# Low parts of 15 weight units: from VectorE, one instruction each, to GpSimd, four instructions each

## The chip, the cores and the metric

The kernel runs on one core of one Trainium2 chip. The metric is the device time of one launch in microseconds (us), from three timed runs of each kernel, and one further execution of each is profiled by the hardware. A core has TensorE (PE in the profile, with its weight loads as PEld), VectorE (DVE), ScalarE (ACT), GpSimd (POOL) and SyncE (SP, which here only starts transfers). They run side by side, each in the order of its own queue, and wait for one another through semaphores. SBUF is the on-chip memory, PSUM the memory into which TensorE writes.

## The reference

Two transformer blocks run over 512 tokens of width 1024. The first block normalizes its input, projects it with `w_in`, and feeds two branches: a dilated window attention and an RWKV-7 time mix with 16 heads of 64. The branches are gated, projected, added, and followed by a feed-forward layer. The second block is pooling, windowed attention and another feed-forward layer. The part that matters here is the time mix, a recurrence over the tokens:

```python
def step(state, inp):
    r_t, w_t, k_t, v_t, kk_t, a_t = inp
    sa = jnp.einsum('bhij,bhj->bhi', state, -kk_t)
    state = (state * w_t[:, :, None, :]
             + sa[..., None] * (kk_t * a_t)[:, :, None, :]
             + v_t[..., None] * k_t[:, :, None, :])
    y_t = jnp.einsum('bhij,bhj->bhi', state, r_t)
    return state, y_t
```

## The kernel before

**Weights.** All weight matrices arrive as 2048-column units of 1 MB (128 partitions of 2048 fp32 numbers). A ring of three slots holds them. For every unit, SP loads `w_raw`; ScalarE copies it to a rounded high part `w_hi` (`hi`, L1326); one engine subtracts to get the low part `w_lo = w_raw - w_hi`; and TensorE multiplies with high and low parts, three matmuls for each product (L616 to L618, in a helper). A slot is loaded again once TensorE has finished with its unit. The low part is made by GpSimd for 111 units (L607) and by VectorE for the 15 units 17 to 31 (L2245), which are those split during the RWKV steps. `low_part` tells TensorE which semaphore counts a unit's low part: `lo_ready` for GpSimd, `lo_dve` for VectorE.

**The RWKV steps.** The 16 heads are worked in 8 pairs, and the 512 tokens in 4 chunks of 128. Ten steps, p = -2 to 7, form a software pipeline: step p does the recurrence of pair p, the chunk inverse of pair p+1, and the preparation of pair p+2. The instruction order of every engine in a step is written out by hand. TensorE has few matmuls of its own in a step, and between them it does the projections of later weights, in "halves" of a unit (L616 to L618); how many go into each gap is a table (`SLOTS3` and so on). Three halves belong to a step, called first, middle and last, so a step uses one and a half units.

**Where the low parts stand.** When a unit's turn has come, ScalarE makes its high part at a place in the step given by hand. For seven units (20, 22, 23, 25, 26, 28, 29) that place is early in a step, for three (21, 24, 27) it is near the end of one, behind the half called middle, and units 17 to 19, 30 and 31 stand in steps -2, -1 and 7. VectorE makes the low part with `weights_behind`: for the seven units just behind the first level of the chunk inverse (L2358), and for units 21, 24 and 27 at that same place of the next step.

**Names of VectorE's work.** `tinv` and `tinv_t` (L2358 and, at the end of the inverse, L2373) are the inverse and its transpose, made from SBUF tiles `inverse` or `level` and masks `sides` and `consts`; the first `tinv` of a step reads PSUM. L2356 copies blocks from PSUM under a mask. `grams(b, t)` (L2394) copies the products of chunk t from PSUM; TensorE's next gram matmuls (L1140) wait for it. `normed` (L2417, L2418) finishes the output of pair p from SBUF tiles.

Of the kernel before, what the change touches and what calls it, by code (L numbers as in the profile page):

```python
# [12 lines left out]
ALU = mybir.AluOpType  # L13
# [8 lines left out]
UNIT = 2048  # L22
# [23 lines left out]
RING = 3  # L46
# [34 lines left out]
UNIT0, USE0, UNITS, USES = {}, {}, {}, {}  # L81
# [130 lines left out]
def build(nc, x, wpack, lora_wa, lora_g, params, rel_bias, post_gains, sink, ctab, btab, icount, out):  # L212
# [8 lines left out]
    with ExitStack() as ctx:  # L221
# [9 lines left out]
        def fixed(name, shape, dt=F32):  # L231
            return place(name, shape, dt)[0]
# [12 lines left out]
        def sem(name):  # L245
            return ctx.enter_context(nc.semaphore(name))
# [10 lines left out]
        raw = fixed("w_raw", [P, RING, UNIT])  # L257
        Wl = place("w_lo", [P, RING, UNIT], F32R, at=top[0] - 4 * RING * UNIT)[0]
        Wh = fixed("w_hi", [P, RING, UNIT], F32R)
# [120 lines left out]
            sem(n) for n in ("ident_in", "consts_in", "params_in", "rel_in", "bucket_in"))  # L380
        x_in = [sem(f"x_in{t}") for t in range(NT)]
        unit_in = [sem(f"unit_in{r}") for r in range(RING)]
        hi_ready, lo_ready, lo_dve = sem("hi_ready"), sem("lo_ready"), sem("lo_dve")
        pair_full = sem("pair_full")
        half_done = sem("half_done")
        row_full = sem("row_full")
# [73 lines left out]
            return unit_in[n % RING], 16 * sum(1 + split_load(m) for m in range(n % RING, n + 1, RING))  # L460


        DVE_LO0, DVE_LO1 = UNIT0["gate1_first"], UNIT0["rwkvb"] + 1

        def low_part(n):

            if n < DVE_LO0:
                return lo_ready, n + 1
            if n < DVE_LO1:
                return lo_dve, n - DVE_LO0 + 1  # L470
            return lo_ready, n + 1 - (DVE_LO1 - DVE_LO0)


        def half_taken(n):
# [9 lines left out]
        def unit_behind(n):  # L484

            return UNIT0["lora"] + n // 2 + 2
# [16 lines left out]
        def f32(ap):  # L503
            return ap.bitcast(F32)

        def bank(b, n=512):
            return ps[:, b, 0:n]
# [19 lines left out]
        for hp in range(2):  # L527
            for j in range(NT):
# [11 lines left out]
                for b in range(b0, 4):  # L540
                    for e in range(2):
                        ch = slice((2 * hp + e) * HD, (2 * hp + e + 1) * HD)
                        v = V1[:, j - 1 + b, ch] if b < 2 else VC[:, b - 2, j, ch]
# [5 lines left out]
        for j in range(Q_HEADS2 // 2):  # L549
            for qt in range(NT):  # L550
# [4 lines left out]
                n = (hi - lo) * P  # L555
                pairs2.append(dict(
                    n=n, j=j, rows=rows, bias=AD[:, x0:x0 + n], out=O2[:, j, qt * P:(qt + 1) * P],
                    q=[Q2[rows[h], j, qt * P:(qt + 1) * P] for h in range(2)],
# [39 lines left out]
        @block.gpsimd  # L598
        def _(pool):


            for n in range(N_UNITS):
                if DVE_LO0 <= n < DVE_LO1:
                    continue
                slot = n % RING
                pool.wait_ge(hi_ready, n + 1)
                nc.gpsimd.tensor_tensor(Wl[:, slot, :], raw[:, slot, :], f32(Wh[:, slot, :]),  # L607
                                        ALU.subtract).then_inc(lo_ready, 1)

        @block.tensor  # L610
        def _(pe):
# [1404 lines left out]
        def _(dve):  # L2016
            order = Order(dve, dve_order)
            v = nc.vector
# [202 lines left out]
            def cast4(ap):  # L2221

                return ap.unsqueeze(1).to_broadcast([P, NT, P])
# [11 lines left out]
            def inc(ins, name):  # L2235
                ins.then_inc(rs[name], 1)

            def weights_behind(n, piece=None):

                if n is not None and n % 2 and unit_behind(n) >= DVE_LO0:  # L2240
                    unit = unit_behind(n)
                    slot = unit % RING
                    dve.wait_ge(hi_ready, unit + 1)
                    c = slice(UNIT) if piece is None else slice(piece * UNIT // 2, (piece + 1) * UNIT // 2)
                    ins = v.tensor_tensor(Wl[:, slot, c], raw[:, slot, c], f32(Wh[:, slot, c]), ALU.subtract)  # L2245
                    if piece != 0:
                        ins.then_inc(lo_dve, 1)

            def parts(c):
                return (RKV[:, c % 2, j, :] for j in range(3))  # L2250

# [169 lines left out]
            def step(p):  # L2421

                a, b, c = p, p + 1, p + 2
                has_a, has_b, has_c = 0 <= a, 0 <= b < PAIRS, c < PAIRS
                first, middle, _ = STEP_HALVES[p]
                before = STEP_HALVES[p - 1][1] if p > -1 else None
                last = STEP_HALVES[p - 1][2] if p > -2 else None
                if has_b:
                    inverse_grams(b)
                shift_half(last)  # L2430
                if has_a:
                    state(a, 0)
                if has_b:
                    level_t(b, 1, 0)
                    level_t(b, 1, 1)
                if p == 7:
                    dve.wait_ge(split_hi, 1)
                    v.tensor_tensor(OAl[:], OAT[:], f32(OAh[:]), ALU.subtract).then_inc(split_lo, 1)
                    output_lo(0)
                weights_behind(before)  # L2440
                if p < 7:
                    weights_behind(last)
                if 0 <= p < 7:
                    weights_behind(first)
                if p == -2:
                    dve.wait_ge(sides_in, 16)
                    order(v.tensor_scalar(Z[:], cast4(ident), -1.0, None, ALU.mult))
                if has_b:
                    level_t(b, 2, 0)
                    level_t(b, 2, 1)  # L2450
                if has_a:
                    state(a, 1)
                if has_c:
                    decay_sums(c)
                if p == -1:
                    level_t(b, 3, 0)
                if has_c:
                    key_scale(c)
                if p == 7:
                    weights_behind(last)  # L2460
                shift_half(first)
                if has_b and p != -1:
                    level_t(b, 3, 0)
                if has_a:
                    state(a, 2)
                if p == 7:
                    weights_behind(middle)
                    output_lo(1)
                    output_lo(2)
                if has_b:  # L2470
                    level_t(b, 3, 1)
                if has_c:
                    key_root(c)
                if has_b:
                    head_grams(b, 0)
                    head_grams(b, 1)
                    level_t(b, 4, 0)
                    level_t(b, 4, 1)
                if has_c:
                    bonus_terms(c)  # L2480
                    decay_args(c)
                    if p != 5:
                        key_norm(c)
                if not has_a:
                    weights_behind(first)
                if has_b:
                    level_t(b, 5, 0)
                if has_c:
                    if p == 5:
                        key_norm(c)  # L2490
                    rates(c)
                if has_b:
                    level_t(b, 5, 1)
                if has_c:
                    queries(c)
                if p == -2:
                    for h in range(2):
                        order(v.memset(GM[h][:], 0.0))
                if p < 7:
                    shift_half(middle)  # L2500
                if has_b:
                    level_t(b, 6, 0)
                if p == -2:
                    weights_behind(middle)
                if p == 7:
                    output_lo(3)
                if has_b:
                    grams(b, 0)
                if has_a:
                    norm_root(a)  # L2510
                if has_b:
                    level_t(b, 6, 1)
                    grams(b, 1)
                if has_a and p < 7:
                    normed_first(a)
                if has_b:
                    head_inverses(b, 0)
                if p == 7:
                    branch_gate(0)
                    branch_gate(1)  # L2520
                if p == 7:
                    normed_first(a)
                if has_a:
                    normed(a)
                if has_b:
                    grams(b, 2)
                    head_inverses(b, 1)
                    centred_values(b)
                    grams(b, 3)
                if has_c:  # L2530
                    bonus(c)
                    rate_keys(c)
                if has_b:
                    refine_t(b)
                if has_c:
                    keys(c)
# [86 lines left out]
            for i, it in enumerate(pairs2):  # L2623
                st, n = 16 + 8 * (i % 2), it["n"]
# [4 lines left out]
                for h in range(2):  # L2629
                    ins = v.scalar_tensor_tensor(LG[:, h, 1:n + 1], it["bias"], it["slopes"][h], bank(4 + h, n),  # L2630
                                                 ALU.mult, ALU.add)
# [13 lines left out]
            for u in range(2):  # L2645
                d = USE0["group"] + u
                dve.wait_ge(split_hi, 2 + len(OR_PARTS) + u)
                for c in range(2):
                    g = 2 * u + c
                    last = v.scalar_tensor_tensor(YPl[:, g, :], bank(2 * (d % 2) + c), pcol("pool_scale", g),  # L2650
                                                  f32(YPh[:, g, :]), ALU.mult, ALU.subtract)
# [103 lines left out]
```

## Time and profile before

| | |
|---|---|
| time, median of 3 runs | 1813.86 us (1811.67 to 1813.9) |
| the profiled execution: its own time, its span | 1814.15 us, 1812.3 us |
| mean granted TensorE clock | 0.989 |
| busy share of the span: PE, PEld, DVE, ACT, POOL | 97%, 80%, 47%, 40%, 28% |
| low parts on POOL, on DVE | 111, 15 |
| RWKV steps -2 to 7 in the span | about 238 to 700 us |

The span runs from the first instruction to the last; 1.85 us of the execution's time lie around it. Busy shares are averages over stages with different limits. In a row of the timeline the first number is the start in us from the beginning of the span, the second the duration in us; then come the engine, the line of the kernel, the operation, the tile written and the tiles read, the shapes and how many instructions the row joins. Brackets give the idle time of that engine ahead of the row and what ended it.

### The profile page before, as it was taken

How to read it: one execution, taken by the hardware profiler on the slowest of the kernel's cores; microseconds unless marked ns; L12 is line 12 of the kernel's file. 1: busy time of each engine (PE TensorE's matmuls, PEld its weight loads, DVE VectorE, ACT ScalarE, POOL GpSimd, SP SyncE). 2: the span in 40 equal slices, each digit the busy share in tenths (PEclk: the TensorE clock that was granted, in tenths of full speed). 3: DMA queues.
4: the chain of work that ended last, by engine and by line, in shares of the span. 5: the costliest groups of instructions: out<-in, count | busy, mean ns of one | idle time of the engine just before them, and what ended most of it. 6: DMA issues, size and time to landing. Idle time of an engine off the chain costs nothing.

```text
span 1812.3 us, 22240 instructions
## 1 busy us (share of the span) xinstructions
PE 1755.4 (97%) x9406; PEld 1446.2 (80%) x9406; DVE 846.5 (47%) x1220; ACT 728.9 (40%) x1093; POOL 514.2 (28%) x115
## 2 busy tenths in 40 slices
PE   7999998999999999999999999999999999999997
PEld 6897777888877788878888888787778888888886
DVE  2015248898989963351123443608755411123343
ACT  5234364555556543252223222525662422222222
POOL 3432310000000002524444444333234354444442
PEclk9999998999999999999999999999999999999999
DMA  4431240001100133422222222221122222222221
GB/s 174 167 133 49 86 151 27 25 27 38 40 27 24 30 111 140 146 98 93 93 93 93 104 105 93 98 99 57 63 91 93 105 93 93 93 99 110 93 93 70
DMA packets 55158, 159.46 MB, mean 88 GB/s; under 512 B 3439, under 2 KB 33007, under 8 KB 40340
## 3 DMA queue, kind: packets, MB, share of 16 engines
q1 hardware_dynamic: 42620, 135.80, 21.4%
q10 hardware_dynamic: 12440, 22.24, 3.5%
q8 instruction: 75, 1.23, 0.3%
q14 instruction: 23, 0.19, 0.0%
HBM read 150.41 MB, written 9.19 MB: 88 GB/s over the span
## 4 chain that ended last, share of the span: by engine, by line
PE 83%; DVE 9%; ACT 4%; issue 2%; POOL 1%; DMA 1%; ACTq 0%; DVEq 0%
PE ps L616 24%; PE ps L618 23%; PE ps L617 23%; PE ps L1062 2%; POOL w_lo L607 1%; PE ps L1050 1%; ACT w_hi L1326 1%; PE ps L1140 1%; DVE x_res L2052 1%; PE ps L979 1%; DVE inverse L2356 1%; PE ps L1104 1%; DVE ht_lo L2035 1%; PE ps L1070 1%; PE ps L791 1%
## 5 line engine op out<-in xcount | busy, mean ns | idle before, releaser
L607 POOL TENSOR_TENSOR w_lo<-w_raw,w_hi 128x2048 fp32r<-128x2048 f32 x111 | 514.0, 4631 | 1268.0 <-ACT w_hi L1326 1268.0
L616 PE MATMUL ps<-ht_hi,w_hi 128*128 128x512 f32 (+1 forms) x1304 | 523.8, 402 | 14.5 <-DVE ht_lo L2035 4.7
L618 PE MATMUL ps<-ht_hi,w_lo 128*128 128x512 f32 (+1 forms) x1304 | 500.0, 383 | 0.0
L617 PE MATMUL ps<-ht_lo,w_hi 128*128 128x512 f32 (+1 forms) x1304 | 499.4, 383 | 0.0
L1326 ACT ACTIVATE w_hi<-w_raw 128x2048 fp32r<-128x2048 f32 x126 | 241.3, 1916 | 460.7 <-PE ps L618 408.9
L616 PEld LDWEIGHTS ps<-ht_hi,w_hi 128*128 128x128 f32 x1304 | 249.0, 191 | 75.6 <-issue 21.6
L618 PEld LDWEIGHTS ps<-ht_hi,w_lo 128*128 128x128 f32 x1304 | 248.7, 191 | 48.6
L617 PEld LDWEIGHTS ps<-ht_lo,w_hi 128*128 128x128 f32 x1304 | 249.6, 191 | 39.6 <-issue 1.7
L2572 DVE TENSOR_TENSOR hid_lo<-hidden,hid_hi 128x1024 fp32r<-128x1024 f32 x27 | 129.3, 4788 | 149.1 <-ACT hid_hi L1857 149.1
L616 PE MATMUL ps<-w_hi,hid_hi 128*128 128x512 f32 x432 | 168.3, 389 | 0.0
L618 PE MATMUL ps<-w_hi,hid_lo 128*128 128x512 f32 x432 | 168.1, 389 | 0.0
L617 PE MATMUL ps<-w_lo,hid_hi 128*128 128x512 f32 x432 | 168.0, 389 | 0.0
L618 PEld LDWEIGHTS ps<-w_hi,hid_lo 128*128 128x128 f32 x432 | 81.1, 188 | 16.9
L617 PEld LDWEIGHTS ps<-w_lo,hid_hi 128*128 128x128 f32 x432 | 81.1, 188 | 16.8
L616 PEld LDWEIGHTS ps<-w_hi,hid_hi 128*128 128x128 f32 x432 | 81.1, 188 | 16.7
L616 PE MATMUL ps<-w_hi,ht_hi 128*128 128x512 f32 (+2 forms) x256 | 86.2, 337 | 0.9 <-DVE ht_lo L2547 0.9
L618 PE MATMUL ps<-w_hi,ht_lo 128*128 128x512 f32 (+2 forms) x256 | 85.8, 335 | 0.0
L617 PE MATMUL ps<-w_lo,ht_hi 128*128 128x512 f32 (+2 forms) x256 | 85.8, 335 | 0.0
L2581 DVE TENSOR_TENSOR hidden<-ps,gate_act 128x1024 f32<-128x1024 f32 x16 | 19.6, 1224 | 132.7 <-ACT gate_act L1896 132.7
L2356 DVE COPY_PREDICATED inverse<-consts,ps 128x512 f32<-128x512 int32 x80 | 58.2, 728 | 34.9 <-PE ps L1062 32.1
L1896 ACT ACTIVATE gate_act<-ps 128x1024 f32<-128x1024 f32 x16 | 16.5, 1029 | 123.0 <-PE ps L618 123.0
L2668 DVE TENSOR_TENSOR hidden<-ps,hidden 128x1024 f32<-128x1024 f32 x11 | 13.5, 1224 | 96.0 <-PE ps L618 96.0
(326 smaller groups left out, 2372.2 us busy)
## 6 DMA issues: line engine op xcount, KB each, us to landing
w_raw<-in_wpack SPq DMA_DIRECT2D x114, 1024.0 KB, 4.8
w_raw<-in_wpack SPq DMA_DIRECT2D x24, 512.0 KB, 5.2
x_res<-in_x SPq DMA_DIRECT2D x4, 512.0 KB, 6.4
gate_back<-gate_dram ACTq DMA_DIRECT2D x2, 1024.0 KB, 7.1
gate<-gate_dram ACTq DMA_DIRECT2D x1, 2048.0 KB, 8.3
x_res<-in_x ACTq DMA_DIRECT2D x1, 2048.0 KB, 7.8
out_x<-y_tok ACTq DMA_DIRECT2D x4, 512.0 KB, 4.0
bias_skewed_dram<-bias_rows_dram ACTq DMA_DIRECT2D x1, 1792.0 KB, 10.8
```

Source lines behind the costliest of these rows:

```text
L607: nc.gpsimd.tensor_tensor(Wl[:, slot, :], raw[:, slot, :], f32(Wh[:, slot, :]), ALU.subtract).then_inc(lo_ready, 1)
L616: mm(dst, wh, ah, start=first, stop=False)
L617: mm(dst, wh, al, start=False, stop=False)
L618: return mm(dst, wl, ah, start=False, stop=last)
L791: last = mm(bank(4 + h, it["n"]), it["q"][h], it["k"][h], start=True, stop=True)
L979: last = mm(dst[:, 2 * t:2 * t + 2], src[:, tok(t)], root_cols(ones_head), start=True, stop=True)
L1050: last = mm(ps[:, 5, tok(t)], Mb[:, t, :], Tb[0][:, t, :], start=True, stop=True)
L1062: last = mm(ps[:, (4, 6)[k], tok(t)], (tt, x)[k], (x, tt)[k], start=True, stop=True)
L1326: actf(Wh[:, n % RING, :], raw[:, n % RING, :], ACT.Copy).then_inc(hi_ready, 1)
L2356: order(v.copy_predicated(Wf[k][:], blocks(lv - 1), src))
L2572: v.tensor_tensor(HIl[:, 2 * g:2 * g + 2, :], HID[:, 2 * g:2 * g + 2, :], f32(HIh[:, g % RING, :, :]), ALU.subtract).then_inc(hid_lo, 1)
L2581: v.tensor_tensor(HID[:, 2 * u:2 * u + 2, :], ps[:, 2 * (d % 2):2 * (d % 2) + 2, :], SG[:], ALU.mult).then_inc(pair_taken[d % 2], 1)
```

## The change

GpSimd makes all low parts, in the order of the units, with one semaphore `lo_ready`. For units 17 to 31 it does so in four instructions of 512 columns each; only the last one counts the semaphore up. `weights_behind` and all calls of it leave VectorE's program; ScalarE's program, which has a function of that name too, stays as it is.

```diff
-        DVE_LO0, DVE_LO1 = UNIT0["gate1_first"], UNIT0["rwkvb"] + 1
+        FINE_LO0, FINE_LO1 = UNIT0["gate1_first"], UNIT0["rwkvb"] + 1
 
         def low_part(n):
 
-            if n < DVE_LO0:
-                return lo_ready, n + 1
-            if n < DVE_LO1:
-                return lo_dve, n - DVE_LO0 + 1
-            return lo_ready, n + 1 - (DVE_LO1 - DVE_LO0)
+            return lo_ready, n + 1
...
             for n in range(N_UNITS):
-                if DVE_LO0 <= n < DVE_LO1:
-                    continue
                 slot = n % RING
                 pool.wait_ge(hi_ready, n + 1)
-                nc.gpsimd.tensor_tensor(Wl[:, slot, :], raw[:, slot, :], f32(Wh[:, slot, :]),
-                                        ALU.subtract).then_inc(lo_ready, 1)
+                parts = 4 if FINE_LO0 <= n < FINE_LO1 else 1
+                for q in range(parts):
+                    c = slice(q * UNIT // parts, (q + 1) * UNIT // parts)
+                    last = nc.gpsimd.tensor_tensor(Wl[:, slot, c], raw[:, slot, c], f32(Wh[:, slot, c]), ALU.subtract)
+                last.then_inc(lo_ready, 1)
...
-            def weights_behind(n, piece=None):
-
-                if n is not None and n % 2 and unit_behind(n) >= DVE_LO0:
-                    unit = unit_behind(n)
-                    slot = unit % RING
-                    dve.wait_ge(hi_ready, unit + 1)
-                    c = slice(UNIT) if piece is None else slice(piece * UNIT // 2, (piece + 1) * UNIT // 2)
-                    ins = v.tensor_tensor(Wl[:, slot, c], raw[:, slot, c], f32(Wh[:, slot, c]), ALU.subtract)
-                    if piece != 0:
-                        ins.then_inc(lo_dve, 1)
...
-                weights_behind(before)
-                if p < 7:
-                    weights_behind(last)
-                if 0 <= p < 7:
-                    weights_behind(first)
...
-                if p == 7:
-                    weights_behind(last)
...
-                    weights_behind(middle)
...
-                if not has_a:
-                    weights_behind(first)
...
-                if p == -2:
-                    weights_behind(middle)
```

## Rows read from the trace of the kernel before

**Rows 1.** Busy time by engine in a stretch (PE, PEld, DVE, ACT, POOL; clock): step 1.

```profile
366.20:418.00 51.80, 50.87 (x353) 41.77 (x353) 47.17 (x84) 29.33 (x51) 0.00 (x0) 1.00 0.10 26
```

**Rows 2.** TensorE's waits in the steps: total us, times, longest us.

```profile
PE ps L1140 <- DVE gram L2394: 1.7, 7, 0.3
```

**Rows 3.** Low parts by engine: duration in ns, least/median/most, first and last start.

```profile
L2245 DVE TENSOR_TENSOR w_lo<-w_raw,w_hi x15: 2280/2283/2293, 246.4 to 683.3; 128x2048 fp32r<-128x2048 f32 x15
...
L607 POOL TENSOR_TENSOR w_lo<-w_raw,w_hi x111: 4519/4605/5373, 11.7 to 1777.1; 128x2048 fp32r<-128x2048 f32 x111
```

**Rows 4.** Timeline of DVE behind two low parts, early in step 1.

```profile
370.76 4.48 DVE L2245 TENSOR_TENSOR w_lo<-w_raw,w_hi 128x2048 fp32r<-128x2048 f32 x2
376.50 0.74 DVE L2356 COPY_PREDICATED inverse<-consts,ps 128x512 f32<-128x512 int32 x1 [1.26 <-PE ps L1062]
```

**Rows 5.** Timeline of POOL and DVE around a low part on POOL, after the steps.

```profile
774.89 4.61 POOL L607 TENSOR_TENSOR w_lo<-w_raw,w_hi 128x2048 fp32r<-128x2048 f32 x1 [6.45 <-ACT w_hi L1326]
...
775.95 1.23 DVE L2046 TENSOR_TENSOR y_tok<-ps,gains 128x1024 f32<-128x1024 f32 x1 [24.87 <-ACT y_tok L1331]
...
777.41 3.18 DVE L2052 SCALAR_TENSOR_TENSOR x_res<-y_tok,stat,x_res 128x1024 f32<-128x1024 f32 x1
```

**Rows 6.** Costliest groups of the page: busy us, mean ns, idle before them.

```profile
L2572 DVE TENSOR_TENSOR hid_lo<-hidden,hid_hi 128x1024 fp32r<-128x1024 f32 x27 | 129.3, 4788 | 149.1 <-ACT hid_hi L1857 149.1
```

**Rows 7.** Timeline of DVE and POOL in the first attention.

```profile
144.93 6.47 DVE L2172 TENSOR_SCALAR logits_low<-logits_low,factors 128x256 f32<-128x256 f32 x8
...
146.39 4.60 POOL L607 TENSOR_TENSOR w_lo<-w_raw,w_hi 128x2048 fp32r<-128x2048 f32 x1 [15.71 <-ACT w_hi L1326]
```

**Rows 8.** Timeline of ACT and DVE late in step 0, around unit 21.

```profile
352.05 1.90 ACT L1326 ACTIVATE w_hi<-w_raw 128x2048 fp32r<-128x2048 f32 x1
...
354.64 0.69 DVE L2373 TENSOR_TENSOR tinv<-inverse,sides 128x512 fp32r<-128x512 f32 x1 [0.67 <-ACT inverse L1620]
...
356.76 0.75 DVE L2418 SCALAR_TENSOR_TENSOR rwkv_out<-rwkv_out,params_sb,rwkv_gate 128x512 f32<-128x512 f32 x1
...
358.04 0.58 DVE L2394 COPY_PREDICATED gram<-consts,ps 128x384 f32<-128x384 int32 x1
```

**Rows 9.** Timeline of PE in the same stretch.

```profile
357.89 1.95 PE L1070 MATMUL ps<-tinv,gram_inv 128*128 128x128 f32 x16
359.76 0.70 PE L1140 MATMUL ps<-ra,kb 64*128 64x256 f32 x4
```

**Rows 10.** Timeline of ACT, DVE and PE early in step 1, around unit 22.

```profile
367.00 1.90 ACT L1326 ACTIVATE w_hi<-w_raw 128x2048 fp32r<-128x2048 f32 x1
...
370.16 0.68 DVE L2358 TENSOR_TENSOR tinv_t<-level,sides 128x512 fp32r<-128x512 f32 x1
...
370.99 0.63 ACT L1612 ACTIVATE level<-gram_inv 128x512 fp32r<-128x512 f32 x1
...
372.98 0.53 PE L1050 MATMUL ps<-tinv,level 128*128 128x128 f32 x3
```

**Rows 11.** Timeline of PE, the same place of step -1.

```profile
270.18 0.47 PE L1050 MATMUL ps<-tinv,level 128*128 128x128 f32 x1 [0.48 <-ACT level L1612]
```

**Rows 12.** Timeline of PE, three instructions that ended an idle time.

```profile
286.98 0.45 PE L1062 MATMUL ps<-xinv,tinv_t 128*128 128x128 f32 x1 [2.89 <-DVE tinv_t L2358]
...
794.56 0.43 PE L616 MATMUL ps<-ht_hi,w_hi 128*128 128x256 f32 x1 [2.22 <-DVE ht_lo L2035]
...
1349.89 0.47 PE L616 MATMUL ps<-yp_hi,w_hi 128*128 128x512 f32 x1 [1.53 <-DVE yp_lo L2650]
```

**Rows 13.** Busy time and clock in stretches behind these three.

```profile
286.10:292.93 6.83, 5.95 (x23) 5.40 (x24) 6.55 (x13) 0.86 (x3) 0.00 (x0) 0.50 0.00 0
...
794.69:798.10 3.41, 3.41 (x17) 3.41 (x18) 3.34 (x6) 0.81 (x3) 0.00 (x0) 0.50 1.01 428
...
1349.90:1354.00 4.10, 4.10 (x18) 3.36 (x19) 1.62 (x3) 3.56 (x2) 2.27 (x1) 1.00 0.58 240
```

**Rows 14.** Timeline of POOL, two low parts back to back.

```profile
751.70 9.18 POOL L607 TENSOR_TENSOR w_lo<-w_raw,w_hi 128x2048 fp32r<-128x2048 f32 x2 [9.38 <-ACT w_hi L1326]
```

More of the change, by code:

```diff
@@ L382, in build @@
         unit_in = [sem(f"unit_in{r}") for r in range(RING)]
-        hi_ready, lo_ready, lo_dve = sem("hi_ready"), sem("lo_ready"), sem("lo_dve")
+        hi_ready, lo_ready = sem("hi_ready"), sem("lo_ready")
         pair_full = sem("pair_full")
```

## Prediction

> **What bounds the kernel now.** I read the busy times by stretch first. In step 1, which stands for the steps 0 to 4, TensorE is busy for 50.87 of 51.80 us, VectorE for 47.17, and GpSimd does nothing [rows 1]. So TensorE is the bound, with VectorE close behind it, and a delay on VectorE shows in the time once it passes the slack ahead of the TensorE instruction that needs it. Second, the waits: over all steps the wait of the gram matmuls for VectorE's copies adds up to 1.7 us in 7 pieces [rows 2], so the hand-written order leaves almost nothing to win there, but is tight. Third, the timeline around the 15 low parts. Each takes VectorE 2.28 us, against 4.6 us on GpSimd [rows 3]. They stand where VectorE has nothing better to do: behind the two in step 1 it still waits 1.26 us for TensorE [rows 4].
>
> **What is removed.** 15 instructions of 2.283 us, 34.2 us of VectorE [rows 3]. I price this gain at nothing, because the work that follows them waits for TensorE anyway: without the two low parts of step 1 the wait would be 4.48 + 1.26 = 5.74 us instead of 1.26, and L2356 would start at 376.50 all the same [rows 4].
>
> **What is added, and whom it holds up.** 60 instructions on GpSimd, whose queue is empty in the steps; it issues no transfer, and SP's loads wait for TensorE's use of the slot as before. ScalarE makes the high parts at the same places. A quarter of 4.605 us is 1.15 us [rows 3]; I take that, between 1.0 and 1.3 us as a fixed part of an instruction may come out. A whole unit is then ready some 4.6 to 7 us after its high part. For units 21, 24 and 27 that is earlier than today, since VectorE makes them only in the next step (370.76 us for unit 21, whose high part is there at 352.05 + 1.90 = 353.95 us) [rows 4, 8]. For the others it is at most a few us later, and they are due half a step on or more, so TensorE doesn't wait for them.
>
> The cost is on VectorE. While GpSimd runs a low part, a VectorE instruction that reads PSUM passes (L2046, 1.23 us), but one that reads two SBUF tiles stands until GpSimd is done: L2052 began at 777.41 and ended at 780.59 us, 1.09 us behind the end of GpSimd's at 779.50 [rows 5]. The 27 `hid_lo` of 128x1024 take 4.79 us each in the same way [rows 6], where 1.23 us is the price of that shape without a block. A running VectorE chain doesn't keep GpSimd out: eight `logits_low` had begun at 144.93, GpSimd started at 146.39 and took its usual 4.60, and the eight took 6.47 us together [rows 7]. So I let the two engines take turns, one quarter, one VectorE instruction, and so on, in the order in which they ask.
>
> *Units 21, 24, 27, late in steps 0, 2 and 4.* GpSimd starts unit 21 at 354.00. From 354.64 on VectorE has four instructions in a row that read SBUF alone: L2373 twice, L2417, L2418, the last due at 356.76 [rows 8]. Turn by turn: quarter 354.00 to 355.15; L2373 to 355.84; quarter to 356.99; L2373 to 357.68; quarter to 358.83; L2417 (0.74 us) to 359.57; quarter to 360.72. L2418 starts at 360.72 instead of 356.76: 3.96 us late. Behind it stand the copies L2394 of chunk 2, which end at 358.04 + 0.58 = 358.62 [rows 8], and TensorE's next gram matmuls, L1140, start at 359.76 [rows 9]. The slack is 1.14 us, less about 0.05 us for the signal: 1.1 us. Ahead of it L1070 at 357.89 needs the first L2373, which now ends at 355.84, in time. TensorE is late by 3.96 - 1.1 = 2.86 us. With quarters of 1.0 or 1.3 us it would be 2.3 or 3.4 us. As everything later in the queue moves along, none of it comes back. Three units: 8.6 us.
>
> *What a stall of that length does to the clock.* After TensorE had stood for 2.89 us (ahead of 286.98) and 2.22 us (794.56), the granted clock was 0.5, that is 1.2 instead of 2.4 GHz, for 6.83 and 3.41 us; after 1.53 us (1349.89) it stayed at 1.00 [rows 12, 13]. So I expect a stretch of 1.2 GHz behind each of the three stalls. At half the clock a busy stretch of 3.41 us loses 1.7 us, one of 6.83 us 3.4 us. I take 1.7, as the stretch at 794.69 has TensorE busy throughout, as it is in these steps, while the longer one has further idle time. Three times: 5.1 us; bounds 0 and 10.2.
>
> *Units 20, 22, 23, 25, 26, 28, 29, early in a step.* The high part of unit 22 is ready at 368.90, `tinv_t` (L2358, two SBUF tiles) asks at 370.16, 1.26 us later [rows 10], just as the second quarter begins; VectorE has no such instruction for some 6 us after it [rows 4]. It waits 0 to 1.15 us. ScalarE's `level` needs it, and TensorE takes that at 372.98, where it was ready at 370.99 + 0.63 = 371.62 [rows 10]: 1.36 us of slack. Cost nothing, as long as `tinv_t` waits for one quarter alone.
>
> *Units 17 to 19, 30, 31.* In step -1 TensorE already waits 0.48 us for `level` [rows 11], so unit 19 costs what `tinv_t` waits, 0 to 1.15 us; unit 17 meets a short root instruction, with the same bounds less some slack. I take 0.5 us for each. Units 18, 30 and 31 fall into idle stretches of VectorE.
>
> The sum: 8.6 + 5.1 + 1.0 - 0 = 14.7 us on the profiled 1814.15, so 1828.9. That execution lies 0.3 us above the median of the runs, 1813.86, from which I forecast 1828.6. Bounds of the same case: three stalls of 2.3 us without a clock loss give 1821; three of 3.4 us with 3.4 us of clock loss and 2.3 us for units 17 and 19 give 1837.
>
> The turns rest on who gets the memory port between two quarters. The Trainium skill, "SBUF — State Buffer", section "Who interferes with whom", says that whoever issues first holds the shared ports for its whole instruction and the other is blocked fully; the blocked L2052 agrees [rows 5], and by that rule a quarter is what has to be waited for, and the sum stands.
>
> **Rivals.** *A, GpSimd doesn't let go between quarters.* Two whole low parts ran back to back in 9.18 us, without a gap [rows 14], and nothing waited on VectorE then, so the trace doesn't say whether the next quarter or the waiting instruction goes first. If the quarter does, the first blocked instruction waits up to 4.6 us. Units 21, 24, 27 still cost 2.86 us each, for the same four quarters lie ahead of L2418. But `tinv_t` early in a step would start at 368.95 + 4.6 = 373.55 instead of 370.16, 3.4 us late, 2.0 us beyond its slack, in seven steps: 14 us. Units 17 and 19 would cost about 3 us each. That is 8.6 + 5.1 + 14 + 6 = 33.7 us, and up to 12 us of clock more: 1848 to 1860 us, about 1852. Against it speaks that VectorE went on at once when a low part ended [rows 5].
>
> The Trainium skill, "GPSIMD Engine Reference", section "Instruction dispatch", states that a core of GpSimd begins its share of the next instruction as soon as its share of this one is done, without waiting for the other cores. That speaks for rival A: the quarters would run as one instruction; no row here shows it.
>
> *B, VectorE's chain goes first.* If GpSimd's next quarter has to wait until a VectorE chain leaves a gap, L2373 waits 0.51 us for the first quarter, the rest of the chain follows 0.5 us late, and the slack of 1.1 us swallows it. Then the time stays, 1814 to 1816, about 1815: not slower. What decides is whether the first L2417 passes ahead of the third quarter: two quarters within the chain, 0.51 + 1.11 = 1.6 us, would still cost 0.5 us each time. The eight `logits_low` speak against it [rows 7].
>
> *C, faster.* The freed 34.2 us count where TensorE waits for VectorE. The longest such wait of the steps is the 2.89 us in step -1, with 6.83 us of half clock behind it [rows 12, 13]. Were VectorE 0.7 us earlier there, the idle time would be shorter than the 2.22 us seen ahead of a slow stretch, and 0.7 + 3.4 = 4.1 us would be won: 1810 us. But VectorE waits for TensorE between its low part of that step and this place.
>
> **How the numbers follow.** Turns (my forecast) 0.62, own range 1821 to 1837; A 0.15; B 0.17; C 0.06. Leaving out A and C, 0.21 in all, the range would end at B's 1814; I let it begin at 1812 to take in the spread of the runs, and end at 1838. About 0.2% (3.6 us) is what a measurement of this kernel can tell from no change: slower 0.62 + 0.15 = 0.77 and 0.01 of B, so 0.78; the same 0.16; faster 0.06.
>
> **What would show it.** In the profile after: L2358 and L2373 with two SBUF tiles lengthened to at most some 1.9 us (right), to 4 or 5 us (A), or hardly (B); in steps 0, 2 and 4 a wait of L1140 for `gram` L2394 near 2.9 us, and a clock of 0.5 behind it; no wait of L1050 for `level` in steps 0 to 6; no wait of L616 to L618 for `w_lo`. I am wrong if the quarters cost much more than 1.15 us each, if the three stalls pass without a fall of the clock, or if other VectorE instructions hold GpSimd up so long that TensorE waits for a low part.

## The result, and the profile after

The changed kernel takes 1823.62 us, the median of 4 runs (1822.38 to 1825.13), against 1813.01 us of the kernel before in the same comparison (4 runs, 1811.67 to 1813.9). The ratio is 1.0062 [1.0047, 1.0076]: slower by 8.5 to 13.8 us. The forecast was 1828.6 us, slower, in a range of 1812 to 1838. The profiled execution took 1824.3 us.

Read first the page's busy times. Against the kernel before (846.5 us on VectorE, 514.2 us on GpSimd), VectorE gave up its low parts and GpSimd took them; TensorE has no less to do than before, so the freed time can count only where a wait of TensorE becomes shorter.

```profile
PE 1757.8 (96%) x9406; PEld 1446.9 (79%) x9406; DVE 828.6 (45%) x1205; ACT 728.7 (40%) x1093; POOL 598.5 (33%) x175
```

The same stretch of step 1 as in [rows 1], 2.6 us later now, shows this at work. TensorE is busy for 50.90 us where it was 50.87, VectorE for 42.77 where it was 47.17, GpSimd for 5.49 where it was 0.00. The stretch is 51.80 us long as before: nothing is won in it, and nothing lost.

```profile
368.78:420.58 51.80, 50.90 (x356) 41.76 (x352) 42.77 (x82) 29.36 (x51) 5.49 (x4) 1.00 0.09 25
```

Then TensorE's waits in the steps (total us, times, longest us). The wait for `gram` was 1.7 us in 7 pieces with 0.3 us as the longest [rows 2]; it is 8.3 us in 10 pieces now, three of them of 2.2 us. That is 6.6 us more. The waits for `level`, `tinv` and `tinv_t` are those of before, and unit 17 brought one small new wait, of L982 for `norm_sq`. (Line numbers of the changed kernel are 3 lower on TensorE, GpSimd and ScalarE, and 14 lower on VectorE in most places: L1140 is L1137, L2373 is L2359.)

```profile
PE ps L1137 <- DVE gram L2380: 8.3, 10, 2.2
PE ps L1059 <- DVE tinv_t L2344: 3.2, 2, 2.9
...
PE ps L1039 <- DVE level L2330: 2.7, 2, 2.3
PE ps L1047 <- DVE tinv L2344: 2.0, 4, 0.9
...
PE ps L982 <- ACT norm_sq L1563: 0.3, 1, 0.3
```

Where the three pieces come from is in the timelines of the four engines around unit 21, late in step 0 (start us, us, engine, line, operation, tiles; in brackets the idle time before it and what ended it).

```profile
350.84 1.91 ACT L1323 ACTIVATE w_hi<-w_raw 128x2048 fp32r<-128x2048 f32 x1
...
352.82 1.27 POOL L604 TENSOR_TENSOR w_lo<-w_raw,w_hi 128x512 fp32r<-128x512 f32 x1 [31.36 <-ACT w_hi L1323]
354.06 3.42 POOL L604 TENSOR_TENSOR w_lo<-w_raw,w_hi 128x512 fp32r<-128x512 f32 x2
355.75 3.40 POOL L604 TENSOR_TENSOR w_lo<-w_raw,w_hi 128x512 fp32r<-128x512 f32 x2
...
353.43 1.22 DVE L2359 TENSOR_TENSOR tinv<-inverse,sides 128x512 fp32r<-128x512 f32 x1 [0.68 <-ACT inverse L1617]
354.68 1.66 DVE L2359 TENSOR_TENSOR tinv<-inverse,consts 128x512 fp32r<-128x512 f32 x1
356.26 1.76 DVE L2403 SCALAR_TENSOR_TENSOR rwkv_out<-rwkv_out,params_sb,bonus 128x512 f32<-128x512 f32 x1
358.06 1.64 DVE L2404 SCALAR_TENSOR_TENSOR rwkv_out<-rwkv_out,params_sb,rwkv_gate 128x512 f32<-128x512 f32 x1
359.74 0.58 DVE L2380 COPY_PREDICATED gram<-consts,ps 128x384 f32<-128x384 int32 x1
...
360.22 0.57 DVE L2380 COPY_PREDICATED gram<-consts,ps 128x384 f32<-128x384 int32 x1
...
356.80 1.84 PE L1067 MATMUL ps<-tinv,gram_inv 128*128 128x128 f32 x15
360.84 0.49 PE L1137 MATMUL ps<-ra,kb 64*128 64x256 f32 x2 [2.20 <-DVE gram L2380]
```

The turns are plain to see. The quarters start at 352.82, 354.06, 355.75 and 357.44 (357.48, where the row of two that began at 354.06 ends, less an overlap of 0.04) and the last ends at 355.75 + 3.40 = 359.15. The four VectorE instructions, 0.69 to 0.75 us long before [rows 8], take 1.22, 1.66, 1.76 and 1.64 us, each ending soon after a quarter has ended. TensorE's L1067 started 1.09 us earlier than in the execution of before (356.80 against 357.89, [rows 9]; its slow stretches in step -1 were shorter), and L1137 started 1.08 us later (360.84 against 359.76): this one place costs 2.17 us. Counted from the matmul right ahead of each stall, the places of units 21, 24 and 27 cost 2.27, 2.26 and 2.26 us.

Early in step 1, unit 22 does no harm. `tinv_t` starts at 372.92, as the first quarter ends (371.73 + 1.28 = 373.01), and lasts 0.68 us as before [rows 10]. TensorE's L1047 follows its work without a wait. VectorE idles for 5.67 us behind it, where it idled for 1.26 us behind its two low parts [rows 4]: this is the freed time, spent waiting for TensorE.

```profile
371.73 5.49 POOL L604 TENSOR_TENSOR w_lo<-w_raw,w_hi 128x512 fp32r<-128x512 f32 x4 [12.58 <-ACT w_hi L1323]
...
372.92 0.68 DVE L2344 TENSOR_TENSOR tinv_t<-level,sides 128x512 fp32r<-128x512 f32 x1
379.27 0.74 DVE L2342 COPY_PREDICATED inverse<-consts,ps 128x512 f32<-128x512 int32 x1 [5.67 <-PE ps L1059]
...
375.75 0.64 PE L1047 MATMUL ps<-tinv,level 128*128 128x128 f32 x4
```

Unit 19, in step -1, does no harm either. `tinv_t` is lengthened by 0.07 us, and TensorE is as late behind its L1047 (1.76 us) as ahead of it (1.77 us).

```profile
270.42 0.75 DVE L2344 TENSOR_TENSOR tinv_t<-level,sides 128x512 fp32r<-128x512 f32 x1
```

The clock behind the three stalls, as in [rows 13] (busy times by engine, then the granted clock). It fell to 0.50, that is 1.2 instead of 2.4 GHz, behind the first two, 1.65 us after the end of the first stall and at the end of the second, and stayed at 1.00 behind the third.

```profile
362.49:365.90 3.41, 3.41 (x12) 2.37 (x11) 3.32 (x8) 1.57 (x3) 0.00 (x0) 0.50 0.06 16
468.30:471.71 3.41, 3.31 (x12) 2.62 (x13) 3.34 (x8) 1.85 (x3) 0.00 (x0) 0.50 0.00 0
575.80:579.20 3.40, 3.40 (x22) 2.62 (x22) 3.33 (x7) 2.42 (x4) 0.00 (x0) 1.00 0.00 0
```

The two falls cost 1.7 and 1.5 us, by the starts of TensorE's instructions in both traces. In step -1 the stretches at 0.50 were shorter than before, although the idle times ahead of them were the same (2.89 us ahead of L1059, as in [rows 12]): 6.83 and 3.41 us in place of 10.24 and 6.83 us. That gave 3.0 us back. Ahead of the steps it was the other way: the slow stretch near 153 us is longer than before, with no changed instruction ahead of it. The rows are the one of after, then the one of before.

```profile
150.87:161.11 10.24, 8.22 (x23) 6.83 (x24) 7.42 (x17) 2.65 (x9) 0.76 (x1) 0.50 0.01 2
152.98:159.81 6.83, 6.83 (x21) 5.69 (x21) 4.79 (x13) 2.65 (x9) 0.00 (x0) 0.50 0.01 2
```

So the 10.0 us by which TensorE's last stages run later are, one after the other along the trace: 1.26 us ahead of the first changed instruction, 0.5 us at unit 17, nothing at unit 19, 3.0 us won by the clock in step -1, 2.27 + 2.26 + 2.26 = 6.8 us in the three stalls, some 3.3 us from the clock and the work close behind two of them, and 1.1 us behind the steps.

### The profile page after: what moved, and what is told of

The parts are those of the page before. It is cut to its first block, busy times and chain, and to the rows that moved or that the text cites. A ratio compares the mean times of both kernels' runs of the same rounds, so it can differ in the third digit from the quotient of the medians.

```text
span 1822.5 us, 22285 instructions
## 1 busy us (share of the span) xinstructions
PE 1757.8 (96%) x9406; PEld 1446.9 (79%) x9406; DVE 828.6 (45%) x1205; ACT 728.7 (40%) x1093; POOL 598.5 (33%) x175
## 4 chain that ended last, share of the span: by engine, by line
PE 81%; DVE 11%; ACT 4%; issue 2%; POOL 1%; DMA 1%; ACTq 0%; DVEq 0%
PE ps L613 24%; PE ps L614 23%; PE ps L615 23%; PE ps L1059 2%; ACT w_hi L1323 1%; PE ps L1047 1%; DVE x_res L2049 1%; POOL w_lo L604 1%; PE ps L976 1%; DVE inverse L2342 1%; DVE ht_lo L2032 1%; DVE tinv L2359 1%; PE ps L1101 1%; PE ps L788 1%; PE ps L813 1%
## 5 line engine op out<-in xcount | busy, mean ns | idle before, releaser
L604 POOL TENSOR_TENSOR w_lo<-w_raw,w_hi 128x2048 fp32r<-128x2048 f32 (+1 forms) x171 | 598.3, 3510 | 1193.9 <-ACT w_hi L1323 1193.8
```

The costliest lines, as they stand in the source:

```text
L604: last = nc.gpsimd.tensor_tensor(Wl[:, slot, c], raw[:, slot, c], f32(Wh[:, slot, c]), ALU.subtract)
```

## The experiments

The theory T was the one of the prediction: GpSimd's quarters and VectorE's SBUF instructions take turns, and the loss sits in units 21, 24 and 27, where four such instructions stand in a row ahead of the `gram` copies. The rivals, named in each expectation, put the loss elsewhere or the cause into something else.

**Three units back on VectorE.** All of the change but units 21, 24 and 27, which VectorE makes again at their old places.

```diff
+        ON_DVE = (21, 24, 27)
...
             for n in range(N_UNITS):
+                if n in ON_DVE:
+                    continue
...
+                if n is not None and n % 2 and unit_behind(n) in ON_DVE:
```

> The changed kernel, but units 21, 24 and 27 have their low parts from VectorE again, at the places of before; the other twelve stay on GpSimd in quarters. Theory T (the loss comes from these three units alone, whose quarters take turns with four SBUF-only instructions of VectorE ahead of the gram copies, 2.2 us each, and from the clock behind these stalls): the waits of the gram matmuls for VectorE fall back from 8.3 us to about 1.7, no clock fall in steps 0 to 4, and the time is that of before plus 0.6 us for units 17 and 19, about 1813.6 us. Rival R (the loss is spread over all GpSimd work beside VectorE, in proportion to the units moved): 12 of 15 units keep 0.8 of the 10.6 us, about 1821.5 us.

Measured: 1815.51 us (12 runs, 1809.42 to 1817.28), ratio to the kernel before 1.0009 [0.9998, 1.0019]. The wait for `gram` is again what it was in [rows 2], and the one of unit 17 is left. Two of TensorE's waits:

```profile
PE ps L1141 <- DVE gram L2395: 1.7, 7, 0.3
PE ps L986 <- ACT norm_sq L1567: 0.3, 1, 0.3
```

By that interval the twelve other units together cost no more than 1.9 per mille (3.4 us). The medians alone lie 4.1 us apart (1811.43 us for the kernel before in this comparison), as the times of both kernels spread over some 7 us. The trace is sharper: TensorE is 0.10 us late ahead of unit 17 and 0.34 us late behind step 4. That 27.4 us less work on VectorE (12 times 2.283 us) leaves the time where it was shows that the freed time is worth nothing.

**These three alone on GpSimd.** The opposite: the kernel before, with only units 21, 24 and 27 moved, in quarters.

```diff
+        ON_DVE = [n for n in range(FINE_LO0, FINE_LO1) if n not in (21, 24, 27)]
...
-                if DVE_LO0 <= n < DVE_LO1:
+                if n in ON_DVE:
                     continue
...
+                parts = 4 if FINE_LO0 <= n < FINE_LO1 else 1
```

> The kernel before, but units 21, 24 and 27 have their low parts from GpSimd, in quarters, behind their high parts; the other twelve stay on VectorE. Theory T: three stalls of the gram matmuls of 2.2 us, 6.6 us, and 1.5 us of half clock behind none to all three of them, together 6.6 to 11.1 us: about 1822 us, nearly the whole loss of the change. Rival R: 3 of 15 units bring 0.2 of the 10.6 us, about 1815 us.

Measured: 1819.85 us (5 runs, 1819.05 to 1822.19), ratio 1.0042 [1.003, 1.0054], or 7.6 us. Its trace has the three stalls in TensorE's waits, and no fall of the clock behind any; shown are the first stall and the 7 us around it, at a granted clock of 1.00.

```profile
PE ps L1141 <- DVE gram L2395: 8.4, 10, 2.2
```

TensorE's timeline at the first stall:

```profile
361.44 0.70 PE L1141 MATMUL ps<-ra,kb 64*128 64x256 f32 x4 [2.23 <-DVE gram L2395]
```

Busy times and clock around it:

```profile
359.20:366.20 7.00, 4.77 (x28) 3.76 (x28) 6.89 (x14) 4.87 (x7) 0.55 (x1) 1.00 0.06 19
```

Against the trace of before, each stall makes TensorE later by 2.26 to 2.30 us, and hardly anything else does. So three units carry 0.42% of the 0.62%, with the first experiment's 0.09% beside it; the intervals cover the rest.

**The same work later.** The changed kernel, but GpSimd starts units 21, 24 and 27 only when VectorE has made `kb`, the last tile that it makes for that step, which lies behind the four instructions and the `gram` copies.

```diff
                 pool.wait_ge(hi_ready, n + 1)
+                if n in (21, 24, 27):
+                    pool.wait_ge(rs["kb_ready"], {21: 3, 24: 5, 27: 7}[n])
```

> The changed kernel with one more wait: GpSimd starts units 21, 24 and 27 only when VectorE has finished its chain of that step (the last instruction of its step, which writes kb), some 12 us later. The same instructions run. Theory T: the turns with the four SBUF-only instructions are gone; what is left is at most one quarter, 0.2 to 1.1 us, ahead of the level instruction of the next step, three times, and 0.6 us for units 17 and 19: 1814.5 to 1817 us, no wait of the gram matmuls over 0.4 us, no clock fall in steps 0 to 4. Rival R (all GpSimd work beside VectorE costs): as the changed kernel, about 1823 us.

Measured: 1815.4 us (12 runs, 1811.85 to 1820.32), ratio 1.0015 [1.0003, 1.0028]. The three stalls are gone. In their place TensorE waits 0.43 us three times for `level`, which now meets a quarter (1.03 us instead of 0.69), and the clock fell once, for 3.4 us, behind an idle time of only 0.43 us. TensorE's waits:

```profile
PE ps L1041 <- DVE level L2332: 4.0, 5, 2.3
...
PE ps L1139 <- DVE gram L2382: 1.7, 7, 0.3
```

GpSimd and VectorE in step 1, by the timeline:

```profile
367.81 5.45 POOL L606 TENSOR_TENSOR w_lo<-w_raw,w_hi 128x512 fp32r<-128x512 f32 x4 [43.09 <-DVE kb L2303]
...
369.84 1.03 DVE L2332 TENSOR_TENSOR level<-gram_inv,consts 128x512 fp32r<-128x512 f32 x1
```

Busy times and clock of the fall:

```profile
475.80:479.20 3.40, 3.40 (x9) 2.62 (x10) 1.95 (x3) 1.97 (x4) 3.40 (x4) 0.50 0.00 0
```

It is the place of the work, not the work on GpSimd, that costs the 2.2 us.

**Eight pieces instead of four.** By the turns a shorter piece makes VectorE's wait per turn shorter.

```diff
-                parts = 4 if FINE_LO0 <= n < FINE_LO1 else 1
+                parts = 8 if FINE_LO0 <= n < FINE_LO1 else 1
```

> The changed kernel with eight instructions of 256 columns for each of the 15 units instead of four of 512. Theory T (one turn costs one piece of GpSimd's work, so half the piece is half the wait of each of the four instructions): the chain of four is late by some 1.6 us instead of 3.4, the stall ahead of the gram matmuls is 0.5 to 1.0 us instead of 2.2 and no clock fall follows: 1815 to 1817 us. Rival Q (what counts is the whole of GpSimd's work on a unit, as all of it comes ahead of the chain's end): stalls of 2.2 us or more, as 60 more instructions only add fixed parts, about 1824 us or more.

Measured: 1816.07 us (11 runs, 1814.67 to 1818.28), ratio 1.0024 [1.0016, 1.0033]. VectorE's three later instructions of the chain take 1.11, 1.21 and 1.10 us, some 0.55 us less than beside quarters, and the first is not lengthened. The four take 4.10 us instead of 6.27, so they are 1.2 us late against the kernel before, hardly more than the slack of 1.1 us. The stall is gone; a remainder of 0.5 to 1.0 us had been expected. TensorE's waits:

```profile
PE ps L1039 <- DVE level L2330: 4.0, 5, 2.3
...
PE ps L1137 <- DVE gram L2380: 1.7, 7, 0.3
```

VectorE's timeline late in step 0, ahead of the same `gram` copies:

```profile
357.28 1.11 DVE L2359 TENSOR_TENSOR tinv<-inverse,consts 128x512 fp32r<-128x512 f32 x1
358.32 1.21 DVE L2403 SCALAR_TENSOR_TENSOR rwkv_out<-rwkv_out,params_sb,bonus 128x512 f32<-128x512 f32 x1
359.56 1.10 DVE L2404 SCALAR_TENSOR_TENSOR rwkv_out<-rwkv_out,params_sb,rwkv_gate 128x512 f32<-128x512 f32 x1
```

GpSimd's eight pieces now last until two `tinv_t` behind the copies, which take 0.83 and 1.10 us instead of 0.67 and 0.69. The delay of the queue comes out at `level` of the next step (0.43 us, three times), which itself takes its usual 0.69 us. A smaller piece moves the loss, and leaves it smaller, but not at zero.

**One piece.** All 15 units on GpSimd, whole: rival A's case made real.

```diff
-                parts = 4 if FINE_LO0 <= n < FINE_LO1 else 1
+                parts = 1
```

> The changed kernel with one GpSimd instruction of 2048 columns for each of the 15 units instead of four of 512. Theory T (a blocked VectorE instruction waits for the GpSimd instruction that runs, so its length is the price): units 21, 24 and 27 stall the gram matmuls by 2.5 to 3 us each, 8.4 us; in the seven units early in a step, which cost nothing in quarters because the inverse's transpose slips in between two of them, it now waits some 3.4 us, 2.0 us beyond its slack, 14 us; units 17 and 19 cost 3 us each: 28 us and up to 10 us of half clock, 1840 to 1850 us. Rival R (the cost goes by GpSimd's work, whatever its pieces): as the changed kernel or a little less, 1820 to 1823 us.

Measured: 1852.58 us (4 runs, 1847.46 to 1860.76), ratio 1.022 [1.0189, 1.0251], some 2.6 us above the range of T. Early in a step `tinv_t` now takes 3.95 us instead of 0.68, ScalarE's `level` comes late, and TensorE stands for some 1.6 us; late in a step L2359 takes 4.50 us. Behind the 1.64 us shown here the clock fell, as behind five of the six idle times near 1.6 us in this kernel: the stretches at 0.50 without the run's last add up to 58.0 us, against 34.1 us in the kernel before. TensorE's waits:

```profile
PE ps L1047 <- ACT level L1609: 14.7, 8, 2.7
PE ps L1137 <- DVE gram L2380: 5.2, 10, 1.2
PE ps L1067 <- DVE tinv L2359: 3.7, 3, 1.2
```

VectorE, GpSimd and TensorE late in step 0 and early in step 1, by the timeline:

```profile
361.76 4.50 DVE L2359 TENSOR_TENSOR tinv<-inverse,sides 128x512 fp32r<-128x512 f32 x1 [0.68 <-ACT inverse L1617]
...
378.80 4.58 POOL L604 TENSOR_TENSOR w_lo<-w_raw,w_hi 128x2048 fp32r<-128x2048 f32 x1 [13.09 <-ACT w_hi L1323]
379.97 3.95 DVE L2344 TENSOR_TENSOR tinv_t<-level,sides 128x512 fp32r<-128x512 f32 x1
384.69 0.55 PE L1047 MATMUL ps<-tinv,level 128*128 128x128 f32 x3 [1.64 <-ACT level L1609]
```

Busy times and clock behind it:

```profile
385.60:389.00 3.40, 3.40 (x10) 1.25 (x9) 0.00 (x0) 0.91 (x3) 0.00 (x0) 0.50 0.00 0
```

The split into quarters is thus worth some 29 us, and it works because VectorE gets in between two quarters. It does so in the seven early units, whose waits for `level` are 1.6 to 2.7 us here and none with quarters. Late in a step it wins little: a whole unit costs the chain of four 1.24 and 1.15 us of waits ahead of L1067 and L1137, about the 2.2 us of four quarters.

**The copies first.** The changed kernel, with VectorE's `gram` copies of chunk 2 ahead of L2403 and L2404 in its order.

```diff
+                if has_b:
+                    grams(b, 2)
                 if has_a:
                     normed(a)
                 if has_b:
-                    grams(b, 2)
                     head_inverses(b, 1)
```

> The changed kernel, but VectorE copies the grams of chunk 2 ahead of the two instructions that finish the output of a pair, in every step. Theory T (TensorE stalls because these copies stand behind four blocked instructions): with two blocked ones ahead the copies come in time and the 2.2 us stall of the gram matmuls in steps 0, 2 and 4 goes; the blocked rest shows later in the step, ahead of the bonus matmul, the refinement or the next inverse grams, with 0.3 to 1.3 us in all for each: 1815 to 1818 us. Rival P (the stall comes from the amount of blocked VectorE work, wherever the copies stand): the 2.2 us turn up undiminished at the next instruction that waits, 1821 to 1823 us.

Measured: 1820.24 us (10 runs, 1807.32 to 1822.29, the widest spread of all), ratio 1.0029 [1.0009, 1.0049]. The `gram` wait is back at 1.7 us, so the stall hung on the two instructions ahead of the copies. But the delay of the queue comes out behind them: 0.43 to 0.45 us ahead of L1032 for `kb` and 0.43 us ahead of L1039 for `level`, 0.87 us of waits per unit; with smaller delays TensorE is 1.3 to 1.4 us later for each unit. The median lies above T's 1815 to 1818 us and below P's 1821: the waits moved as T says, the time was missed. In the profiled execution TensorE was 2.68 us late before any changed instruction, with a slow stretch of 10.24 us near 153 us again. TensorE's waits:

```profile
PE ps L1039 <- DVE level L2330: 4.0, 5, 2.3
...
PE ps L1137 <- DVE gram L2380: 1.7, 7, 0.3
PE ps L1032 <- DVE kb L2297: 1.7, 5, 0.4
```

**The changed kernel once more.** One more execution, for the clock behind the three stalls.

> The changed kernel once more, for the clock. Theory C (a stall of 2.2 us leads to a stretch at 1.2 GHz): the same three stalls of 2.2 us, and a fall of the clock behind each. Rival (the fall hangs on more than the stall's length): the three stalls are the same, and the number of falls behind them differs from the two of the first profile or stands at other steps.

Measured: 1822.91 us. The stalls are there again, 2.22, 2.23 and 2.23 us, and behind none of them did the clock fall. The first, by TensorE's timeline:

```profile
363.88 0.70 PE L1137 MATMUL ps<-ra,kb 64*128 64x256 f32 x4 [2.22 <-DVE gram L2380]
```

Busy times and clock behind the three:

```profile
363.90:367.30 3.40, 3.40 (x22) 2.64 (x23) 3.33 (x7) 2.43 (x4) 0.00 (x0) 1.00 0.00 0
469.70:473.10 3.40, 3.40 (x22) 2.62 (x23) 3.33 (x7) 2.41 (x4) 0.00 (x0) 1.00 0.00 0
575.60:579.00 3.40, 3.40 (x22) 2.63 (x23) 3.33 (x7) 2.42 (x4) 0.00 (x0) 1.00 0.00 0
```

In this execution the account is simple: TensorE is later than in the trace of before by 1.56 us ahead of unit 17, 0.47 us at unit 17, and by 2.29, 2.29 and 2.30 us in the stalls, less 0.2 us in step -1: 8.7 us, and the same behind the steps. No version of these is faster than the kernel before.

## Why the prediction was right in direction and 5 us too high

- **TensorE is the bound, and the freed VectorE time is worth nothing: right.** VectorE's idle time behind unit 22's `tinv_t` grew to 5.67 us, and twelve moved units leave the time within 0.19% of before.
- **The turns: right.** Each blocked instruction waits for one quarter alone. Rival A is out: `tinv_t` wasn't held for a unit, and what that would have cost the run with whole units shows. The statement of the Trainium skill, "GPSIMD Engine Reference", section "Instruction dispatch", that a core begins its share of the next instruction as soon as it has finished that of the last, didn't make the quarters run as one here: VectorE came in after each of them. The rule of the Trainium skill in "SBUF — State Buffer", section "Who interferes with whom", that the one that came first keeps the ports for its whole instruction, agrees with the 3.95 us of `tinv_t` beside a whole unit and the 1.22 to 1.76 us beside quarters. Rival B is out too: the chain was held for all four quarters.
- **The three stalls: right place, size too large.** The working had L2418 3.96 us late; its counterpart L2404 ended at 359.70, 6.27 us after the chain began, where it had been 2.87 us, so it was 3.40 us late. A turn was shorter than priced: with a VectorE instruction in it, a quarter starts 1.69 us after the one before (354.06, 355.75, 357.44), where the sum had 1.15 us for the quarter and the recorded 0.69 to 0.74 us for the instruction, 1.84 to 1.89 us. Over the chain that makes the difference of 0.6 us. With the slack of 1.1 us, which held, the stall is 2.2 to 2.3 us in place of 2.86, and the term 6.8 us in place of 8.6.
- **The clock behind the stalls, 5.1 us: this step failed.** The prediction read two idle times followed by slow stretches and one that wasn't as a matter of the idle time's length. Of nine stalls of 2.2 us (three each in the changed kernel's two executions and in the kernel with three units moved) two were followed by a fall; yet 1.64 us were followed by one with whole units, and 0.43 us with the units held back. In the changed kernel's first execution the two falls cost 3.2 us and the shorter slow stretches of step -1 gave 3.0 us back, about nothing in all; in its second the same stalls at the same places of the program brought none. So neither the length of a stall nor the work around it settles whether the clock falls. What does stays open.
- **Units 17 and 19, 1.0 us: half of it.** Unit 17 cost 0.5 us, as priced; unit 19 nothing, as its `tinv_t` came just ahead of the second quarter. The seven early units: right, no wait of L1047 for `level` there, and TensorE waited for no low part in the steps.
- **Rival C, faster: out.** The 2.89 us ahead of L1059 stayed as it was.
- **Left open:** the 1.3 to 1.6 us by which TensorE is late ahead of the first changed instruction, which runs at 243 us. They are a matter of the clock: at 20 us its matmuls stay slow some 1.3 to 1.7 us longer than before, and the slow stretch near 153 us is 10.24 instead of 6.83 us long. That longer stretch stands in both executions of the changed kernel and in those with eighths, the units held back and the copies first, but not with three units back, three units alone or whole units. Whether the change has to do with it, no run shows.

By the terms as measured, 6.8 for the stalls, 0.5 for unit 17 and nothing for unit 19 and the clock behind the stalls, 7.3 us are accounted for out of 10.6 [8.5, 13.8]; the slow stretches ahead of the steps are 1.3 to 1.6 us of the rest. That the forecast would have met the measured time without its clock term (1823.5 us) is luck, as it had no term for that rest.

## What to carry to other kernels

Work moved to an idle engine isn't free when it blocks instructions of a busy engine: price it by the instructions that it meets, counted at the place where it runs, against the slack of what stands behind them. Splitting it lets the other engine in between the pieces, so the delay goes with the number of pieces that it meets in a row. Ahead of a chain of several short instructions even small pieces add up, here to as much as one whole piece. Moving the work or the consumer took part of the delay away and handed the rest to the next consumer. A forecast shouldn't book a loss of clock for each stall because a stall of that length was once followed by one.

## What the runs showed of the hardware that was not expected

- Quarters of 128x512 on GpSimd are recorded with 1.27 us each and start 1.24 us apart. With a VectorE instruction of 128x512 in the turn they start 1.69 us apart, so that instruction adds 0.45 us, less than its own 0.69 us.
- An instruction that asks just as a quarter ends gets in without being lengthened (`tinv_t`, 0.68 us), and the next quarter takes 1.78 us instead of 1.27.
- The time at a granted clock of 0.50 within the steps adds up to 17.1 us in the kernel before and in both executions of the changed one, though in one of them its stretches lie at other places. It is 17.1 us also with three units back, three moved, eighths and the copies first, 20.5 us with the units held back, and 44.4 us with whole units.
